# Weights of every projection but keys and values stand in float32 in two column tiles of TensorE

### What is the reference?

```python
h = rms_norm(x, norm_mix_g)                      # x (1, 512, 1024) float32
proj = h @ w_in                                  # one combined projection
(q_a, k_a, v_a, q_m, k_m, v_m, o_m, i_m, f_m, g_a, g_m) = jnp.split(proj, split_points, axis=-1)
A = moba_attention(rope(q_a), rope(k_a), v_a) @ w_branch_attn           # 8 heads of 64
qm, km = split(silu(causal_dwconv(concat(q_m, k_m), conv_mlstm)))
hm = mlstm_chunkwise(qm, km, v_m, i_m + i_bias, f_m + f_bias)           # 4 heads of 128
M = (rms_norm(hm, mlstm_norm_g) * sigmoid(o_m)) @ w_branch_mlstm
x = x + (sigmoid(g_a) * A + sigmoid(g_m) * M) @ w_out
u = causal_dwconv(rms_norm(x, norm_ffn_g) @ w_up, conv_ffn)             # 2 * 2816 columns, 3 taps
gate, up = jnp.split(u, 2, axis=-1)
x = x + (silu(gate) * up) @ w_down
return rms_norm(x, norm_final_g)
```

### Which lines change?

Every projection except keys and values now goes through `stand`: the weights are stationary, as they are, in float32, 128 x 64 at a time, alternately in the two column halves of the array; the 66 (69) activation columns move. The result has its features in the partitions, and all that follows it is written for that layout: rope of the queries by a swap of partitions, the gates, the merge, the residual `x2T`, the second norm (a matmul with ones gives each column's sum of squares to all partitions, and `rstd2F` scales the up-projection's result in PSUM), the three taps of ConvGLU. The splits of 44 tiles, the tiles `w_hi` and `w_lo` for them, and the transposes `qT`, `qmT`, `mrgT`, `x2T`, `uT` go. The residual enters the down-projection's bank by eight matmuls with the identity. There are 3 slots for upper parts in place of 4 and the lent ones; these and the regions of the input, angles, rows and probabilities are lent to weight tiles once they are free. The down-projection's tile u-2 is used behind up-projection u, the order of the loads with it.

```diff
-N_HI = 4
+N_HI = 3
-UP_BANKS = 6, 7, 0, 1
-LEAD, LATE_LEAD = 4, 6
+UP_BANKS = 2, 3, 4, 5, 0, 1
+W_TILE = 64
...
-          ("GA", 1, 1), ("BA", 0), ("BM", 1), ("mrgT", 0), ("BA", 1), ("OUT", 0, 0), ("mrgT", 1), ("OUT", 1, 0),
-          ("OUT", 0, 1), ("x2T", 0), ("OUT", 1, 1), ("x2T", 1), ("UP", 0, 0), ("UP", 1, 0), ("UP", 0, 1), ("UP", 1, 1)]
+          ("GA", 1, 1), ("BA", 0), ("BM", 1), ("BA", 1), ("OUT", 0, 0), ("OUT", 1, 0), ("OUT", 0, 1), ("OUT", 1, 1),
+          ("UP", 0, 0), ("UP", 1, 0), ("ss2",), ("UP", 0, 1), ("UP", 1, 1)]
 for _u in range(2, NU):
-    ORDER += [("UP", _u, 0), ("UP", _u, 1), ("uT", _u - 2)]
-ORDER += [("DN", 0), ("uT", NU - 2), ("DN", 1), ("uT", NU - 1)] + [("DN", _c) for _c in range(2, NU)]
+    ORDER += [("UP", _u, 0), ("UP", _u, 1), ("DN", _u - 2)]
+ORDER += [("DN", NU - 2), ("DN", NU - 1)]
...
+        for s in range(H_SLOTS):
+            by = (FIRST_HALF, VALUES)[s % 2]
+            lend(at_h + s * SLOT, by, tile_done(by))
+        for s in range(len(SPLITS) - N_HI, len(SPLITS)):
+            lend(hi_at[hi_of[s]], SPLITS[s], tile_done(SPLITS[s]))
+        lend(at_x, INPUT_DONE, ORDER.index(("gates_if",)))
+        lend(at_x + SLOT, INPUT_DONE, ORDER.index(("gates_if",)), ORDER.index(("kv", KA_DONE - 1)))
+        lend(at_p, ANGLES_DONE, ORDER.index(("kv", 10)), ORDER.index(("score", 0)))
+        lend(at_a + SLOT, ROWS_DONE, ORDER.index(("gcol",)), ORDER.index(("kv", SUBS - 4)))
+        for at in (at_x + SLOT, at_a, at_a + SLOT, at_p):
+            lend(at, HEADS_DONE, heads)
+        for at in (at_o, at_s):
+            lend(at, MLSTM_DONE, ORDER.index(("hmT",)))
...
-            def project(tag, load, rows_, hi, lo, first, last, lo_wait=None, middle=None):
-
-
+            def stand(tag, load, width, xs, first, last):
+
+
+                n = LOAD_AT[load]
                 if first:
                     wait_bank(pe, tag)
-                wh, wl = weights(load)
-                dst = B(tag)[0:rows_, :]
-                for k in range(KC):
-                    if middle and k == KC // 2:
-                        middle()
-                    pe.matmul(dst, hi(k), wh[:, k, :], start=first and k == 0, stop=False)
-                    pe.matmul(dst, hi(k), wl[:, k, :], start=False, stop=False)
-                if lo_wait:
-                    lo_wait()
-                for k in range(KC):
-                    ins = pe.matmul(dst, lo(k), wh[:, k, :], start=False, stop=last and k == KC - 1)
+                pe.wait_ge(w_loaded[slot_of[n]], loads_into(n))
+                wv = blocks(raw(n))
+                dst = T(tag, 4, width)
+                for t in range(4):
+                    for k in range(KC):
+                        for at in range(0, P, W_TILE):
+                            c = t * P + at
+                            ins = pe.matmul(dst[at:at + W_TILE, t, :], wv[:, k, c:c + W_TILE], xs(k),
+                                            start=first and t == 0 and k == 0, stop=last and t == 3 and k == KC - 1)
                 ins.then_inc(fullsem(tag) if last else half_used, 1)
...
                 if name == "UP":
                     half = item[2]
-                    pe.wait_ge(h2_hi_ready, half + 1)
-                    project(tag, item, NQ, lambda k: h2_hi[:, KC * half + k, :], lambda k: h2_lo[:, KC * half + k, :],
-                            half == 0, half == 1, lambda: (x2_transposes(1) if item == ("UP", 0, 0) else None,
-                                                           pe.wait_ge(h2_lo_ready, half + 1)))
-                if name == "uT":
-                    wait_freed(pe, ("UP", item[1]))
-                    transposes(tag, u_sb[item[1] % 3], NQ)
+                    pe.wait_ge(h2_ready, half + 1)
+                    stand(tag, item, NQ, lambda k: h2[:, KC * half + k, :], half == 0, half == 1)
```

More of the change, by code:

```diff
@@ L142 @@
 USED = [LOAD_AT[load] for item in ORDER for load in loads_of(item)]
-SPLIT = LOAD_AT[("DN", 0, 0)]
+SPLITS = [n for n, load in enumerate(LOADS) if load[0] in KV]
 def ends_bank(load):
@@ L156, in glu_late @@
 def glu_late(item):
-    if item[0] == "uT":
+    if item[0] == "UP" and item[2]:
         return item[1]
-    if item == ("DN", 2):
+    if item == ("DN", NU - 3):
         return NU
@@ L166 @@
 FIRST_HALF, VALUES = LOAD_AT[(KV[-1], 0, 0)], LOAD_AT[(KV[-1], 0, 1)]
[L171 to L195, removed]
+UPPER_AT = {4 * s - 6: s for s in range(N_HI, len(SPLITS))}
+LOWER_AT = {4 * s - 5: s for s in range(N_HI, len(SPLITS))}
+MLSTM_DONE, ANGLES_DONE, INPUT_DONE, HEADS_DONE, ROWS_DONE = -1, -2, -3, -4, -5
 def plan_banks():
@@ L219, in plan_banks @@
         name = item[0]
+        halves = name in ("GA", "GM", "OUT", "UP")
         attended |= name == "BA"
@@ L228, in plan_banks @@
                 use(("attn",), 7)
+        elif halves and item[2]:
+            under_way.pop(item[:2], None)
         elif name == "UP":
[L230 to L235, removed]
+            use(item[:2], UP_BANKS[item[1] % len(UP_BANKS)])
+        elif name == "ss2":
+            use(item, 7)
         elif name == "DN":
@@ L244, in plan_banks @@
             use(item[:2], next_bank(8 if attended else 7))
-            if name in ("GA", "GM", "OUT"):
+            if halves:
                 under_way[item[:2]] = at[item[:2]][0]
         else:
-            use(item, 4 + turn % 3)
+            while 4 + turn % 3 in under_way.values():
+                turn += 1
+            use(item[:2], 4 + turn % 3)
+            if halves:
+                under_way[item[:2]] = 4 + turn % 3
             turn += 1
@@ L294, in build @@
         hT_lo = place("hT_lo", [P, KT, WIN], F32R, at_h + 2 * SLOT)
-        hi_at = [region(SLOT) for _ in range(N_HI)] + [at_x + i * SLOT for i in range(X_SLOTS)]
+        hi_at = [region(SLOT) for _ in range(N_HI)]
         hi_slots = [place(f"w_hi{i}", [P, CHUNK], F32R, a) for i, a in enumerate(hi_at)]
@@ L354, in build @@
         sinT = place("sinT", [P, NP_, 4, HALF], F32, at_s + NP_ * P * 4)
[L355 to L360, removed]
+        at_k = region(WIN * 4 + 2 * TR)
         mask_f = place("mask_f", [NQ, WIN], F32, at_k)
[L362 to L366, removed]
+        qmT, qcv = (place(n, [P, MH, NQ], F32, at_k + WIN * 4 + i * TR) for i, n in enumerate(("qmT", "qcv")))
+        assert at_s + SLOT <= base[0]
+        h_own, x_ownT = small("h_own", [P, KT, NQM]), small("x_ownT", [P, KT, NQ])
+        gaT, gmT = small("gaT", [P, KT, NQ]), small("gmT", [P, KT, NQ])
+        hmT, aT, gF = small("hmT", [P, MH, NQ]), small("aT", [P, 4, NQ]), small("gF", [P, BW])
         mask_b = small("mask_b", [NQ, WIN], BF16)
@@ L389, in build, with deal @@
-        slot_at += [at_o, at_s + 2 * TR, at_p]
+        slot_at = [region(SLOT) for _ in range(n_base)]
+        slots, lo_slots = [], []
+        def deal(count, at_first, more):
+            place_of = {load: k for k, item in enumerate(ORDER) for load in loads_of(item)}
+            free = [(-1, s, None, len(ORDER)) for s in range(at_first)] + more
+            slot_of, freed_by = [], []
+            for n in range(count):
+                used_at = place_of[LOADS[n]]
+                _, s, by, until = pick = min(f for f in free if used_at < f[3])
+                assert pick[0] < used_at, (n, pick)
+                free.remove(pick)
+                slot_of.append(s)
+                freed_by.append(by)
+                free.append((used_at, s, n, until))
+            return slot_of, freed_by
@@ new lines, in build, with tile_done, lend @@
+        hi_of = [s % N_HI for s in range(len(SPLITS))]
+        def tile_done(n):
+            return next(k for k, item in enumerate(ORDER) if LOADS[n] in loads_of(item))
+        more = []
+        def lend(at, by, begin, end=len(ORDER)):
+            if at not in slot_at:
+                slot_at.append(at)
+            more.append((begin, slot_at.index(at), by, end))
+        heads = ORDER.index(("atT",))
+        for s in range(H_SLOTS):
+            by = (FIRST_HALF, VALUES)[s % 2]
+            lend(at_h + s * SLOT, by, tile_done(by))
@@ L390, in build @@
+        for at in (at_o, at_s):
+            lend(at, MLSTM_DONE, ORDER.index(("hmT",)))
+        slot_of, freed_by = deal(len(LOADS), n_base, more)
         slots = [place(f"w_slot{i}", [P, CHUNK], F32, a) for i, a in enumerate(slot_at)]
         lo_slots = [place(f"w_lo{i}", [P, CHUNK], F32R, a) for i, a in enumerate(slot_at)]
[L394 to L405, removed]
@@ L408, in build @@
[L408 to L416, removed]
@@ L532, in load @@
                 if freed_by[n] == MLSTM_DONE:
-                    sp.wait_ge(hm_lo_ready, 1)
+                    sp.wait_ge(hmT_ready, 1)
                 elif freed_by[n] == ANGLES_DONE:
                     sp.wait_ge(trig_ready, 2)
+                elif freed_by[n] == INPUT_DONE:
+                    sp.wait_ge(h_lo_ready, KT)
+                    sp.wait_ge(hraw_ready, 1)
+                    wait_full(sp, ("gates_if",))
+                elif freed_by[n] == ROWS_DONE:
```

(107 more changed lines are left out.)

342 lines of the change are left out of this document (127 added, 215 removed).

### What did one profiled run look like?

One profiled execution on the slowest core, in us unless ns is written; L12 is line 12 of the kernel. 1 busy time (PEld: TensorE's weight loads), 2 busy tenths in 40 slices (PEclk: granted clock), 3 DMA queues, 4 the chain that ended last, 5 costly groups with the idle time before them and its releaser, 6 DMA issues.

```text
span 289.0 us, 4501 instructions; the slowest of 8 cores (285.2 to 289.0 us)
## 1 busy us (share of the span) xinstructions
PE 270.1 (93%) x1327; PEld 180.3 (62%) x1327; DVE 200.3 (69%) x355; ACT 180.9 (63%) x261; POOL 86.7 (30%) x46
## 2 busy tenths in 40 slices
PE   4698989999899989999999999999999999999990
PEld 4484865787578868778655685656566665663320
DVE  0567785988867477555659899866699996675503
ACT  2547689546243586726589878438999699735401
POOL 1000008059006000784230002864400438950000
PEclk9699999999869999999999999999999999999997
DMA  6999991277820421199499999999999999999931
GB/s 89 278 310 361 308 341 35 122 277 214 296 87 0 145 86 62 29 310 312 168 315 291 336 333 337 297 378 335 330 331 330 386 330 323 339 337 344 341 126 36
DMA packets 11830, 72.29 MB, mean 250 GB/s; under 512 B 1365, under 2 KB 1621, under 8 KB 3743
## 3 DMA queue, kind: packets, MB, share of 16 engines
q1 hardware_dynamic: 11583, 71.73, 75.5%
q10 hardware_dynamic: 224, 0.28, 0.3%
HBM read 71.48 MB, written 0.26 MB: 248 GB/s over the span
## 4 chain that ended last, share of the span: by engine, by line
PE 60%; DVE 15%; DMA 11%; issue 6%; SPq 3%; ACT 3%; DVEq 1%; ACTq 0%
PE ps L1321 12%; PE ps L1316 12%; PE ps L1317 12%; DMA w_slot<-w 11%; PE ps L1291 5%; PE ps L1292 5%; PE ps L1293 5%; DVE w_lo L525 2%; PE ps L1328 2%; DVE cacc L1049 2%; SPq L546 2%; ACT ps L708 1%; PE ps L1502 1%; PE ps L1488 1%; PE ps L1443 1%
## 5 line engine op out<-in xcount | busy, mean ns | idle before, releaser
L610 POOL TENSOR_TENSOR w_lo<-w_slot,w_hi 128x1024 fp32r<-128x1024 f32 x30 | 83.1, 2801 | 128.8 <-ACT w_hi L627 128.8
L627 ACT ACTIVATE w_hi<-w_slot 128x2048 fp32r<-128x2048 f32 x51 | 96.3, 1917 | 26.8 <-DMA w_slot<-w 15.0
L525 DVE TENSOR_TENSOR w_lo<-w_slot,w_hi 128x2048 fp32r<-128x2048 f32 x36 | 83.1, 2331 | 4.7 <-ACT w_hi L627 2.5
L1316 PE MATMUL ps<-w_hi,h_hi 128*66 128x512 f32 x136 | 53.9, 397 | 0.1
L1317 PE MATMUL ps<-w_lo,h_hi 128*66 128x512 f32 x136 | 53.6, 394 | 0.0
L1321 PE MATMUL ps<-w_hi,h_lo 128*66 128x512 f32 x136 | 37.0, 394 | 0.0
L1291 PE MATMUL ps<-hT_hi,w_hi 128*128 128x512 f32 x64 | 26.7, 417 | 1.2 <-DVE w_lo L525 1.2
L1316 PEld LDWEIGHTS ps<-w_hi,h_hi 128*66 128x66 f32 x136 | 18.6, 136 | 12.7 <-issue 1.4
L1292 PE MATMUL ps<-hT_lo,w_hi 128*128 128x512 f32 x64 | 26.4, 412 | 0.0
L1321 PEld LDWEIGHTS ps<-w_hi,h_lo 128*66 128x66 f32 x136 | 18.4, 137 | 12.6
L1293 PE MATMUL ps<-hT_hi,w_lo 128*128 128x512 f32 x64 | 26.2, 410 | 0.0
(11 more groups left out here) (258 smaller groups left out, 376.7 us busy)
## 6 DMA issues: line engine op xcount, KB each, us to landing
w_slot<-w SPq DMA_DIRECT2D x62, 1024.0 KB, 14.6
xt<-x_tok SPq DMA_DIRECT2D x4, 512.0 KB, 16.5
x_win<-xT SPq DMA_DIRECT2D x4, 256.0 KB, 7.3
w_slot<-w SPq DMA_DIRECT2D x4, 256.0 KB, 8.1
x_win<-xT SPq DMA_DIRECT2D x1, 1024.0 KB, 10.4
x_own<-x_own SPq DMA_DIRECT2D x1, 264.0 KB
x<-x_own SPq DMA_DIRECT2D x1, 264.0 KB
gF<-g_final SPq DMA_DIRECT2D x2, 128.0 KB, 11.4
```

The costliest lines, as they stand in the source:

```text
L525: eng.tensor_tensor(lo(n), raw(n), hi(n).bitcast(F32), ALU.subtract).then_inc(done, 1)
L610: ins = pool.tensor_tensor(lo(n)[:, cols], raw(n)[:, cols], hi(n)[:, cols].bitcast(F32), ALU.subtract)
L627: act.activation(hi(n), raw(n), ACT.Copy).then_inc(hi_ready, 1)
L1316: pe.matmul(dst, hi(k), wh[:, k, :], start=first and k == 0, stop=False)
```

### How long did it take before?

| | us |
|---|---|
| median of 3 executions (289.82 to 302.63) | 293.25 |
| profiled execution, time | 290.51 |
| its span on the slowest core (cores 285.2 to 289.0) | 289.0 |
| PE busy | 270.1 |
| PE weight loads, beside it | 180.3 |
| DVE busy | 200.3 |
| ACT busy | 180.9 |
| POOL busy | 86.7 |
| DMA: 72.29 MB, mean 250 GB/s | |

### What happened to the run time?

New time over old: 1.074, so slower.

The changed kernel takes 313.3 us (median of 4 executions) against 292.3 us for the kernel before (4 executions): ratio 1.074, 95% interval 1.064 to 1.085. It is slower by 7%. The kernel before is read on its core 2 (span 289.0 us).

A forecast was written before the change was run, and what follows sets the result against it. The weight stream over full DMA engines was taken to set the end: 289 us less 33 us of recovered idle time gives 256 us, plus one for attention waits, so 257 us, range 243 to 286.

The forecast's parts named there:

- A tile of weights takes TensorE 1.8 to 2.0 us in place of 2.77, because two column tiles overlap, weight loads too.: Projections on TensorE: 32 float32 matmuls a tile, overlapping as in the down-projection, take 1.8 to 2.0 us, not 2.77.
- 40 tiles behind the keys and values therefore save about 32 us.: TensorE behind the keys and values: the shorter time per tile saves about 32 us over 40 tiles.
- The stream of weights runs ahead between 45 and 130 us and recovers 33 of 37 idle us.: Weight loads: extra and lent slots let DMA run ahead, recovering 33 of 37 us idle from 70 to 130 us.
- The stream then sets the end, 256 us.: End of the kernel: the weight stream still sets it, 289 - 33 = 256 us, store and final norm unchanged.
- The split work goes from ScalarE, VectorE and GpSimd.: High and low halves of 44 tiles leave these three engines, and the transposes behind them leave TensorE; no size given.
- Waits in the attention stage are worth one microsecond.: Attention stage: one microsecond added to the forecast for waits.
- On the other side: the short tiles don't overlap or can't be issued every 28 ns, 3.5 us a tile, 312 us.: Strongest way to slower: 40 tiles cost 29 us more, TensorE alone sets the end, about 312 us; slower had chance 0.20.

### Why was the prediction wrong?

The main cause of the slowdown: the change makes TensorE's program 2.7 times as long (3579 matmul instructions for 1327, each with a weight load), and the program is supplied in blocks of 256 instructions over the DMA engines that the weights keep full. Behind attention TensorE uses a block up in about 4 us, and the next one comes 6.5 to 7.9 us after the last. It stood still for 30.8 us in 16 such pauses on a core whose whole span grew by 14.6 us. Each of the 121 pauses on the eight cores ended 1.07 to 1.66 us after a 16 KB packet of TensorE's instructions had landed, and with full DMA engines such a packet started 4.2 to 5.6 us after TensorE had gone on, in place of 1.1 us. Two runs bind this to both sides of it: with the same program but a part of the weight tiles loaded to a quarter only, that core's span fell from 303.6 to 283.6 us and from 231 to 268 us, with the DMA engines busy to 0.13, it had no pause; with twice the instructions for the same weights the pauses grew to 77.5 to 86.3 us and the time to 392.1 us.

Point by point:

- **A tile of weights takes TensorE 1.8 to 2.0 us in place of 2.77, because two column tiles overlap, weight loads too.** Right, as long as the instructions were there. It took 1.87 to 2.03 us, and 3.65 us when the tiles were made 128 wide. The Trainium skill, "TensorEngine Tiling (Array Packing)", Key Properties, says that different tiles can load weights and multiply in parallel, and these two numbers agree.
- **40 tiles behind the keys and values therefore save about 32 us.** This step failed. It is a sum of busy times, and it left out that 128 loads and matmuls a tile have to be brought to TensorE. On the cores read, from attention's output to the last down-projection matmul, the kernel before needed 107.6 us and the changed one 115.8 us, of which 23.9 us are pauses (12 of them). With part of the weight tiles loaded to a quarter the same stretch took 96.4 us. The saving was too large besides: 30 of the 44 tiles lie in this stretch, and even without the pauses it would have lasted 91.9 us by subtraction, 15.7 less than before and not 32.
- **The stream of weights runs ahead between 45 and 130 us and recovers 33 of 37 idle us.** Wrong as well. The lent slots were full by 70 us (DMA share 0.90 from 40 to 70 us, where it had been 0.51), and then the queue waited for TensorE's use of key and value tiles (51.5 us in three waits): the stream was idle for 48 us from 70 to 130 us. By 130 us 23.7 MB had come, against 24.2 MB before (each the sum of GB/s times length over the windows up to there, on the cores read). A slot gained early moved transfers forward that nobody waited for.
- **The stream then sets the end, 256 us.** Wrong. The transfers were over before 280 us, and TensorE worked until 297.1 us. It never waited for a weight tile. The sum also started from 289 us, the span of one core in one execution, where the time that was forecast had a median of 292.3 us before.
- **The split work goes from ScalarE, VectorE and GpSimd.** Right: VectorE is busy for 133 us where it was 200, ScalarE for 91 us where it was 181 and GpSimd for 6 us where it was 87. The time shows none of it: the chain that ended last runs through the key blocks' convolution on VectorE, and behind attention through TensorE and its pauses.
- **Waits in the attention stage are worth one microsecond.** Too small. The projection of attention's queries (QA) begins 5.7 us later than before: TensorE stopped for 9.4 us at 71 us, where the chain that ended last runs through VectorE's convolutions, among which that of the mLSTM queries was now put. With the projection of these queries back at its former step the stop was still 7.9 us, QA began 3.1 us earlier, and the kernel took 312.5 us, no different within the intervals.
- **On the other side: the short tiles don't overlap or can't be issued every 28 ns, 3.5 us a tile, 312 us.** The time was met by chance: neither reason was. The instructions were issued every 31.6 ns (4.05 us for 128) as long as they were there, and even every 16 ns with four column tiles; they were often not there in time.

What is left of the 21 us between the medians: on the core read here the span grew by 14.6 us, of which 5.7 had arisen before QA. The rest goes with a wider spread of the cores: in the execution of 313.6 us they took from 302.7 us (mean clock 0.941) to 312.0 us (0.878), where the profiled execution of the kernel before had 285.2 to 289.0 us. That was not taken apart. Behind pauses of 2.8 to 3.8 us the granted clock was 0.50 to 0.54 for 2.5 us or more, and a block so hit took 5.50 us in place of 3.96; that a part of the lower clock comes from the pauses is shown, that all of it does is not.

### What carries over to other kernels?

Count the instructions of an engine's program before you trade few long ones for many short ones, and divide: the pace at which the engine uses 256 of them, against the pace at which they come. Here a block came in about 3.5 us with idle DMA engines and in 6.5 to 7.9 us beside a full stream of weights. A run of short instructions that is fine where nothing is being loaded can be starved exactly in the stage in which a kernel streams its weights; in a trace it shows as pauses without a releaser at a fixed count of instructions, each of which ends shortly after a packet of the instruction queue has landed, and the share of busy time hides it. A short run may still pass: at 53 us two such tiles ran without a pause beside full DMA engines, as long matmuls stood before and behind them.

### What did the runs show of the hardware that was not expected?

- The supply of a program depends on the load of the DMA engines, 3.5 us against 6.5 to 7.9 us a block. The packet of 16 KB itself took 0.9 to 1.6 us with full engines and 1.2 to 1.4 us with idle ones; it started later. With at most two weight tiles under way, and the DMA share at 0.92 in place of 0.99, the kernel gained 6 us.
- A clock of 0.50 came without any pause too: with 128 x 128 weights TensorE was busy for 20.00 of 20 us from 160 to 180 us and was granted 0.50, and from 220 us on, as busy, 1.00. It is dear: in one execution of that kernel cores with mean clocks of 0.973 to 0.978 took 330.0 to 332.1 us, and those at 0.849 to 0.898 took 359.3 to 379.3 us. What brought it down, and back, these runs don't show.
- Four column tiles of 32 are no faster than two of 64 for 66 moving columns: 2.06 us for the 128 matmul instructions of a tile in four, 2.03 us for the 64 of a tile in two.
- A no-operation on TensorE is not free: nine of them and a float32r matmul with its load took 0.66 us at a granted clock of 0.50, and 0.66 to 0.73 us at 1.00.
